# The first layer's first down stage split into three fp32r products, with the rotary tables made between its weight passes

**Trace summary.** How to read it: one execution, slowest core, us unless ns; L and a number is a source line. 1 busy time by engine, 2 the same in 40 slices (tenths; PEclk the granted TensorE clock), 3 DMA queues, 4 the chain that set the end, 5 groups by cost and what they waited for, 6 DMA issues and landing times.

```text
span 2579.2 us, 36169 instructions
## 1 busy us (share of the span) xinstructions
PE 2551.8 (99%) x14173; PEld 1800.0 (70%) x14173; DVE 1378.3 (53%) x1777; ACT 835.3 (32%) x1363; POOL 78.4 (3%) x103
## 2 busy tenths in 40 slices
PE   9999999999999999999999999999999999999998
PEld 6889898888888998998889988833333333333333
DVE  7966785698798668748945684222121121112112
ACT  4514441454354245324524362121121121121111
POOL 0000200000000020000001000000000000000000
PEclk9999999999999999999999999999999999999999
DMA  7785343467666833445564545799999999999998
GB/s 231 228 287 176 134 148 147 144 194 232 221 199 212 297 131 131 143 166 166 186 205 143 201 161 209 309 401 427 426 428 428 427 428 428 427 427 428 428 427 359
DMA packets 265915, 702.23 MB, mean 272 GB/s; under 512 B 14404, under 2 KB 156816, under 8 KB 216528
## 3 DMA queue, kind: packets, MB, share of 16 engines
q1 hardware_dynamic: 250992, 650.03, 65.8%
q0 software_dynamic: 12496, 46.90, 5.1%
q10 hardware_dynamic: 2320, 3.83, 0.4%
HBM read 696.47 MB, written 6.60 MB: 273 GB/s over the span
## 4 chain that ended last, share of the span: by engine, by line
PE 85%; DMA 10%; SPq 3%; DVE 1%; ACT 1%; issue 0%; DVEq 0%; ACTq 0%
PE acc L2037 12%; PE acc L2052 6%; PE acc L1200 6%; PE mix L1203 6%; PE acc L1201 6%; PE acc L1302 5%; PE acc L1318 4%; PE acc L1133 3%; PE acc L1252 2%; PE acc L1772 2%; PE acc L1564 2%; PE acc L1150 2%; DMA ring<-in_w 2%; PE mix L2022 2%; PE acc L1260 2%; PE acc L1258 2%
## 5 line engine op out<-in xcount | busy, mean ns | idle before, releaser
L2739 DVE TENSOR_TENSOR ring_parts<-ring,area_parts 128x1536 fp32r<-128x1536 f32 (+1 forms) x181 | 290.9, 1607 | 63.1 <-ACT area_parts L2224 19.4
L3621 DVE COPY zz<-acc 128x512 f32<-128x512 f32 x32 | 22.1, 691 | 525.4 <-PE acc L2037 525.4
L1200 PE MATMUL acc<-area_parts,branch_parts 128*128 128x512 f32 x672 | 266.6, 397 | 2.0 <-DVE big_parts L2739 2.0
L1203 PE MATMUL mix<-zz_parts,big_parts 128*128 128x512 f32 x672 | 262.2, 390 | 0.0
L1201 PE MATMUL acc<-ring_parts,area_parts 128*128 128x512 f32 x672 | 262.0, 390 | 0.0
L2224 ACT ACTIVATE area_parts<-ring 128x1536 fp32r<-128x1536 f32 (+1 forms) x126 | 168.8, 1342 | 146.2 <-PE mix L1203 101.5
L2843 DVE SCALAR_TENSOR_TENSOR zz_parts<-area_parts,ring_parts 128x1536 fp32r<-128x1536 f32 (+1 forms) x126 | 199.2, 1581 | 9.4
L1200 PEld LDWEIGHTS acc<-area_parts,branch_parts 128*128 128x128 f32 x672 | 126.2, 188 | 28.7 <-DVE big_parts L2739 3.6
L1203 PEld LDWEIGHTS mix<-zz_parts,big_parts 128*128 128x128 f32 x672 | 126.2, 188 | 27.2
L1201 PEld LDWEIGHTS acc<-ring_parts,area_parts 128*128 128x128 f32 x672 | 126.4, 188 | 25.0
L2215 ACT ACTIVATE area<-acc 128x512 f32<-128x512 f32 (+1 forms) x67 | 32.0, 478 | 341.7 <-PE acc L1966 331.6
(11 more groups left out here) (600 smaller groups left out, 4941.8 us busy)
## 6 DMA issues: line engine op xcount, KB each, us to landing
big<-in_w SPq DMA_DIRECT2D x77, 1024.0 KB, 25.5
ring<-in_w SPq DMA_DIRECT2D x76, 1024.0 KB, 25.7
ring<-in_w_in SPq DMA_DIRECT2D x72, 1024.0 KB, 7.0
area<-in_w SPq DMA_DIRECT2D x58, 1024.0 KB, 25.5
ring<-in_ffn_up SPq DMA_DIRECT2D x86, 640.0 KB, 5.6
spare<-in_w SPq DMA_DIRECT2D x38, 1024.0 KB, 25.7
ring<-in_ffn_up SPq DMA_DIRECT2D x86, 384.0 KB, 4.3
area<-in_w_ada POOLq DMA_DIRECT2D x24, 1024.0 KB, 7.5
```

The lines of the kernel that those rows point to most:

```text
L1200: pe.matmul(abank(a, b), xg[:, k, half(b)], wg[:, k, :], start=k == 0, stop=False, skip_group_check=True)
L1203: mm = pe.matmul(kbank(a, b), xk[:, k, half(b)], wk[:, k, :], start=k == 0, stop=k == SPLIT - 1, skip_group_check=True)
L2739: return v.tensor_tensor(out, a, b, op)
```

**Old kernel.**

- median of 3 runs: 2579.81 us (2578.34 to 2582.88)
- the profiled execution: 2580.93 us, span from first to last instruction 2579.2 us
- TensorE busy: 2551.8 us, 99% of the span
- VectorE busy: 1378.3 us, 53%
- ScalarE busy: 835.3 us, 32%
- mean DMA rate: 272 GB/s
- mean granted TensorE clock: 0.999

**Computes.**

```python
def swiglu(x, w_up, w_down):          # w_up 1024 x 5632, w_down 2816 x 1024
    a, b = jnp.split(x @ w_up, 2, axis=-1)
    return (jax.nn.silu(a) * b) @ w_down

def rope_tables(positions, dim):      # needed later, by the token mixer
    ang = positions[..., None] * inv_freq
    return jnp.cos(ang), jnp.sin(ang)

for i in range(DEPTH):                # two layers
    x = layer_norm(ALPHA * x + 0.5 * swiglu(x, ffn1_up[i], ffn1_down[i]), ...)
    x = layer_norm(ALPHA * x + token_mix(x, ..., ret_cos, ret_sin, mla_cos, mla_sin), ...)
    x = layer_norm(ALPHA * x + 0.5 * swiglu(x, ffn2_up[i], ffn2_down[i]) + ple, ...)
...
mod = silu(c) @ w_ada + b_ada         # the second block's adaLN, 1024 x 6144
```

**Change tried.** The predicate `split_down` goes; the first down stage of layer 0 is split like the other three. ScalarE's `down_upper` calls for passes 2 and 3 move, in this stage alone, from `layer_norm` to `prepare`, ahead of the wait for the tables' arguments. VectorE's `down_lower` for pass 2 moves between the two rounds of the tables and that for pass 3 behind them, ahead of the small vectors and the two half sums. The calls for passes 4 to 6, and the splitting of the hidden rows, stand where they stand in the other stages.

```diff
-        def split_down(L, s):
-            return (L, s) != (0, 0)
-
         def parts_in(L, s):
-            return {0: 32, 2: 24, 1: 35}[s] if s in (0, 1, 2) else 8 * split_down(L, int(s[-1]))
+            return {0: 32, 2: 24, 1: 35}[s] if s in (0, 1, 2) else 8
...
-                        if split_down(L, n // 2):
-                            down_split(a, 2 * g + part)
-                            continue
-                        down_part(a, part, [abank(a, c)[:, 0:T] for c in range(2)], lambda kk: big[:, kk, :],
-                                  last=(lambda c, mm: mm.then_inc(acc_done, 1)) if part else None,
-                                  between=(lambda: turn(L, 0, 10)) if g == 0 and not part else None)
+                        down_split(a, 2 * g + part)
...
                 act.activation(cond[:, :], v2("c_2", 0, DC), ACT.Silu).then_inc(cond_ready, 1)
+                for u in (1, 2):
+                    down_upper(0, 0, u)
                 act.wait_ge(rope_angle, 1)
...
             def down_upper(L, s, u):
-                if not split_down(L, s):
-                    return
...
-                    if n == 9 and split_down(L, s):
+                    if n == 9:
                         for q in range(2):
                             hidden_upper(L, s, q)
...
-                        for u in ((1, 2), (3, 4), (5,))[m // 2]:
+                        for u in ((1, 2) if (L, n) != (0, 0) else (), (3, 4), (5,))[m // 2]:
                             down_upper(L, n // 2, u)
...
+                    if n == 0:
+                        down_lower(0, 0, 1)
                 v.drain().then_inc(rope_angle, 1)
+                down_lower(0, 0, 2)
                 v.wait_ge(vec2_landed, 16)
...
             def down_lower(L, s, u):
-                if not split_down(L, s):
-                    return
...
-                    if n == 9 and split_down(L, s):
+                    if n == 9:
                         for q in range(2):
                             hidden_lower(L, s, q)
...
-                    if g == 0:
+                    if g == 0 and (L or s):
                         down_lower(L, s, 1)
...
-                        for u in ((2,), (3, 4), (5,))[g]:
+                        for u in ((2,) if L or s else (), (3, 4), (5,))[g]:
                             down_lower(L, s, u)
-                    if split_down(L, s):
-                        for b in range(2):
...
-                    else:
-                        for b in range(2):
-                            bank_done(v, L, a, b)
-                            m = 2 * g + b
-                            v.scalar_tensor_tensor(out=zz[:, m, 0, :], in0=abank(a, b)[:, 0:T], scalar=scale,
-                                                   in1=resid[:, m, :], op0=ALU.mult, op1=ALU.add).then_inc(z_ready, 1)
```

More of the change, by code:

```diff
@@ L2979, in down @@
                     if not len(ada):
-                        for u in ((2,), (3, 4), (5,))[g]:
+                        for u in ((2,) if L or s else (), (3, 4), (5,))[g]:
                             down_lower(L, s, u)
-                    if split_down(L, s):
-                        for b in range(2):
-                            bank_done(v, L, a, b)
-                            m = 2 * g + b
-                            v.scalar_tensor_tensor(out=zz[:, m, 0, :], in0=abank(a, b)[:, T:2 * T], scalar=scale,
-                                                   in1=resid[:, m, :], op0=ALU.mult, op1=ALU.add)
-                        v.drain()
-                        for b in range(2):
-                            m = 2 * g + b
-                            v.scalar_tensor_tensor(out=zz[:, m, 0, :], in0=abank(a, b)[:, 0:T], scalar=scale * (1.0 + 1.0 / STEP),
-                                                   in1=zz[:, m, 0, :], op0=ALU.mult, op1=ALU.add).then_inc(z_ready, 1)
-                    else:
-                        for b in range(2):
-                            bank_done(v, L, a, b)
-                            m = 2 * g + b
-                            v.scalar_tensor_tensor(out=zz[:, m, 0, :], in0=abank(a, b)[:, 0:T], scalar=scale,
-                                                   in1=resid[:, m, :], op0=ALU.mult, op1=ALU.add).then_inc(z_ready, 1)
+                    for b in range(2):
+                        bank_done(v, L, a, b)
+                        m = 2 * g + b
+                        v.scalar_tensor_tensor(out=zz[:, m, 0, :], in0=abank(a, b)[:, T:2 * T], scalar=scale,
+                                               in1=resid[:, m, :], op0=ALU.mult, op1=ALU.add)
+                    v.drain()
+                    for b in range(2):
+                        m = 2 * g + b
+                        v.scalar_tensor_tensor(out=zz[:, m, 0, :], in0=abank(a, b)[:, 0:T], scalar=scale * (1.0 + 1.0 / STEP),
+                                               in1=zz[:, m, 0, :], op0=ALU.mult, op1=ALU.add).then_inc(z_ready, 1)
                     v.drain().then_inc(acc_free[a % 2], 1)
```

**Estimate beforehand.** TensorE, busy for 99% of the span, was taken to bound the kernel, with VectorE's work hidden. Gain, stall and slow clock: -3.7 + 7.7 + 2.7 = +6.7 us, so 2586.5 us; range 2582.5 to 2590.

**After the run.** New time over old: 1.0015, so close to no change.

| | before | after |
|---|---|---|
| median, us | 2579.81 (2577.95 to 2584.02, 17 runs) | 2583.55 (2582.27 to 2585.88, 16 of 17 runs) |
| ratio, 95% interval | | 1.0015 (1.0008 to 1.0021) |
| profiled execution: time / span, us | 2580.93 / 2579.2 | 2583.55 / 2581.7 |

At 0.15% it is within what I had called no change (0.29, against 0.68 for slower), though the interval lies clear of 1.

What follows compares the result with a forecast made beforehand.

Steps and rivals of the forecast that it cites:

- TensorE's gain, -3.7: Layer 0's first down stage: 48 fp32 matmuls replaced, priced by layer 1's twin at 77 ns each, 3.7 us saved.
- The estimate of 5.3: Same stage, alternative not taken: a quarter of each replaced matmul saved, 5.3 us, for a forecast 1.6 us lower.
- The stall, +7.7: Pass 4: TensorE stands from 168.58 to 176.3 us for VectorE's weight split, 7.7 us; bounds 7.2 to 9.6.
- the tables' 0.45 us gap: VectorE's table work: an instruction gap whose not returning would shorten the stall to its lower bound, 7.2 us.
- The late loads that I took for a rival at pass 6: Pass 6's split waiting behind later adaLN loads, part of the more-than-one-stop rival: 2 to 4 us more, chance 0.11.
- The clock, +2.7: After the stop TensorE runs at 1.2 GHz for a while, losing 2.7 us.
- two unlike cases: Low clock near 1660 us (1.5 us lost) and at the program's start (up to 3.9); 2.7 is their middle.
- a later stage took it back: Sign to look for: wait and clock as forecast, but the total does not move.
- the ready operand: Rival: pass 4's split done by 168.6 us, stage shortens like its twins, -3.7 us, 2576.1; chance 0.07.
- the stall without a slow clock: Rival: pass 4's stop is 7.7 us but the clock stays, +4.0 us, 2583.8; chance 0.15.
- the absorbed shift: Rival: the expert stage's weight stream sets the end, so the time stays at 2579.8; chance 0.05.
- the several stops: Rival: third adaLN load lands last or pass 6 waits too, 2 to 4 us more, 2588.5 to 2590.5; chance 0.11.

Runs made afterwards that it cites:

- reordered stage: Changed kernel with VectorE's queue in another order in this stage (pass 4 to 6 splits earlier, some half sums and small vectors later), nothing left out: 2573.96 us, ratio 0.9976.
- the turned queue: Changed kernel with pass 4's split ahead of the first evacuation and pass 5's ahead of the fourth half sum on VectorE: 2585.49 us, ratio 1.0018.
- The filled stop: Changed kernel with 17 unused fp32 matmuls of 256 columns ahead of the fourth pass's wait, keeping TensorE busy: 2584.13 us, ratio 1.0015.
- the shifted kernel before: Kernel before with 17 tiny unused matmuls (68 TensorE instructions) at the program's start, moving its program pieces: 2579.29 us, ratio 0.9996.
- the kernel before with 17 matmuls: Kernel before with 17 unused fp32 matmuls of 256 columns (7.3 us of TensorE work) ahead of its fourth pass: 2586.26 us, ratio 1.0023.
- the shifted changed one: Changed kernel with 17 tiny unused matmuls inside the stop ahead of pass 4's products: 2586.6 us, ratio 1.0022.

**Why the prediction was right, and where it was not.**

**TensorE's gain, -3.7: right.** The reordered stage takes 58.63 us against 62.33, so three fp32r products save 77 ns over one fp32 matmul. The estimate of 5.3 that I had worked out from the Trainium skill (FP8 and Floating Point Precision, TensorE Precision Notes) is not borne out.

**The stall, +7.7: right, its parts less so.** VectorE's queue is the cause: a split one half sum earlier made the wait 4.3 us, two places earlier 1.5, and the reordered queue had none. Within the sum two errors partly cancelled: the third load did come 0.86 us after it was wanted, where I had taken no delay, and the tables' 0.45 us gap did not return. That the wait came out at 7.7 to the tenth is luck. The late loads that I took for a rival at pass 6 did not show here; in the turned queue, where the sixth load was issued 1.4 us later, one did.

**The clock, +2.7: right in kind, too large.** It cost 2.25 and 1.4 us in two traces of the changed kernel, and 1.4 after a stop of 4.3 us; my 2.7 was the middle of two unlike cases. The filled stop shows that the clock is the cause: with TensorE busy it stayed at 1.00 and the products took 3 us. The Trainium skill (TensorE: Matmul & The Clock Gate, HAM oscillation — how this bites in real kernels) says that waits between bursts of matmuls put the array back to half rate: the stops of 4.3 to 7.7 us here agree; after the one of 1.48 us the clock was still 1.00.

**The step that failed: the sum took the rest of the run as unchanged.** The stage lost 7.0 and 5.7 us in two traces; the rest became 2.3 to 4.9 us shorter than the first trace's 2349.6. Of this, 1.4 us is shown: the two projections (35.08 + 35.41 us before, 34.55 + 34.56 after), where a piece of program delays a load in the kernel before. The delay goes when the piece is moved by itself, and comes elsewhere when the changed program is moved. My line "a later stage took it back" was wrong as a mechanism: e.g. the reordered kernel, whose stage is early, has the same short rest.

What is left of the difference is open. Part of it goes by the execution and not by the kernel. One such difference is the low clock near 1660: it is there in four of the twelve traces and not in the other eight, in one of the two traces of each kernel that has two, and is worth 1.2 to 1.3 us. The medians cannot settle it. By them the 68 instructions are worth 2.6 us in the shifted kernel before (1.8 and the later start of 0.8), 1.3 in the kernel before with 17 matmuls (7.3 and 6.0) and 2 in the shifted changed one, and each ratio has an interval of some 2.3 us either way. With 1.4 the change at equal places of its pieces would be +5.1, with 2.6 +6.3 us, near the forecast, and the reordered kernel -4.9 or -3.7.

That a time 3 us under the forecast still fell in the range is luck: its lower end was set for a stop without a slow clock, and the clock did slow. Of the rivals, the ready operand is what the reordered kernel made true, with its price in the stage; the stall without a slow clock is refuted by the rows above, and the absorbed shift by the kernel before with 17 matmuls, where 6.0 of 7.3 us reached the end. Of the several stops only the third load's 0.86 us came.

**What to carry to other kernels.**

When an edit hands work to an engine that is hidden today, write down that engine's queue in order and put each operand's ready time against the time it is wanted, for every pass: here it gave the place of the stop and its 7.7 us. Moving entries forward takes time from a stop only as far as nothing behind them becomes late: one place took 3.4 us from it, while two splits moved forward brought a stop of 6.1 us two passes later. In the order that had no stop, two half sums and some small vectors had left the queue's crowded part; that they had to is not shown. And a few microseconds at the end of a long program can come from where the program's own pieces land among the loads: before a cause is looked for in the edit, shift the program without it.

**What the runs showed of the hardware.**

A 16 KB piece of TensorE's program, fetched in the midst of a weight load of 2 MB, made that load end some 0.8 to 2.1 us later. Where TensorE waited for the load, the two projections were 1.2 to 2.8 us longer together; the medians of whole runs moved by 1.3 to 2.6 us, within or near their intervals. The Trainium skill (Runtime: NRT & Kernel Launch, Instruction fetch mechanics) says that instructions come in blocks of 16 KiB over a queue of their own and that crossing a block is mostly hidden; the size agrees, and what is not hidden here is the delay of the load that it meets. The low clock after a stop did not last equally long: 10.2 and 6.8 us in two traces of one kernel.
